# A hybrid mixer and mixture-of-experts layer on eight cores: half of each down matrix rewritten as bf16 ahead of the experts, x rows seven blocks ahead, three places for weight pieces

## The chip, the cores and the metric

The kernel is one launch on the eight cores of a Trainium2 chip. Each core works through its own part of the tokens and no core waits for another. The metric is the device time of the slowest core in microseconds (us). A profile is one execution; its page and the rows below are those of its slowest core, core 2.

## What is computed

The reference is one layer over x of 4 x 8192 tokens of 1024 elements. Cut to what matters:

```python
xn = rms_norm(h)
h = h + W_out[ mLSTM_heads(xn) ++ gMLP_groups(xn) ]        # causal in time, chunks of 64
# hierarchical mixture of experts: 32 experts, the best 2 for each token
hid = silu(xblk @ w_gate[e]) * (xblk @ w_up[e])            # xblk 128 x 1024, w_gate and w_up 1024 x 512
yb  = hid @ w_down[e]                                      # w_down 512 x 1024
h = h + segment_sum(yb * row_w)
return rms_norm(h, final_g)
```

All inputs are float32. Tokens are sorted by expert into blocks of 128 rows, and each block multiplies with one expert's three matrices. The matmuls of the kernel take bf16.

## The kernel before, in words

Each core has 4096 main tokens (`NT` = 32 tiles of 128) and 4096 tokens ahead of them that only feed the state of the mixer (32 tiles more). One program runs four stages after a setup of some 107 us.

- **The early stage**, steps T = 0 to 31, one tile each: normalise x, project the keys, take values, update the state. In each step VectorE also turns one piece of w_in or w_out into bf16 (`cast(T)`, line 1083, 32 pieces). SyncE loads the pieces into two places, `stage = h1b[0:2]`: in step T it issues an x tile (line 346) and then piece T + 2 (line 380), which waits until piece T is cast. SyncE works strictly in order, so a wait ahead of an x tile holds the pieces behind it back too.
- **The main stage**, T = 32 to 63 and a tail: the whole mixer, the residual (h1 is stored to `h1buf`, its normalised rows to `xn2lin`) and the routing. Here GpSimd does the rsqrts as add and power, first of x (lines 431 and 434), then after `convert` the one-hot rows of the routing (lines 453 and 454, from T = 43 on), then `rsy` for the output of the mixer (lines 475 and 478), then `rsh`. VectorE's y_out (line 1244) waits for `rsy`.
- **Converting, in both of these stages**: `convert(n)` (line 444) is one GpSimd DMA from HBM to HBM that rewrites 32 rows of the gate and up matrices, float32 to bf16, into `wgu_bf`: 1.05 MB read and 0.52 MB written. There is one in each early step and three in each main step, 128 in all. A convert waits until the eighth before it has landed (eight semaphores `wconv`).
- **The expert stage**: 95 blocks. `block_of(t)` deals them out as four streams of up to 24 blocks, and stream t % 4 keeps its expert's weights in place t % 4 of four (`wgu`, 2.10 MB; `wdn`, 1.05 MB). Where a block has the same expert as the one before in its stream, its row numbers lie out of bounds and the gather moves nothing, but it is issued all the same. TensorE's order in step t is gate(t+1) (line 1707), the transposes of hid(t), up(t+1) (line 1715), the transposes of x(t+2) (line 1696), down(t) (line 1733).
- All gathers and the scatter of the result are indirect DMAs of GpSimd, each with its own wait, in this order in step t: `load_gu(t+4)` (line 1608, from `wgu_bf`, after up(t)), `load_dn(t+3)` (line 1615, from float32 `w_dn` with a cast to bf16, after down(t-1)), `store_y(t-1)` (line 1628), `load_x(t+5)` (line 1621, six places `xs`). They all pass through one queue, in the order of issue.
- **The last stage**: 32 tiles read two y rows for each token and h1, add, normalise and store. Nothing but plain loads and stores of 512 KB.

## Time and profile before

| | |
|---|---|
| time, median of 3 runs | 2117.88 us (2110.16 to 2137.26) |
| the profiled execution | 2092.53 us, span of its slowest core 2091.0 us |
| spans of the eight cores | 2035.4 to 2091.0 us |
| TensorE matmul busy | 1459.5 us, 70% |
| VectorE busy | 1134.2 us, 54% |
| ScalarE busy | 885.3 us, 42% |
| GpSimd busy | 876.1 us, 42% |
| DMA packets | 388.59 MB moved, mean 186 GB/s |

The page says how long each engine was busy, not what set the pace. The stages have different limits, so they are read one by one. "DMA share" is the mean busy share of the core's 16 DMA engines, and the GB/s beside it counts the bytes written at the far end of a transfer: a convert counts 0.52 MB where HBM sees 1.57.

### The profile page before, as it was taken

What the parts mean: (1) busy time and instruction counts of PE and PEld (TensorE: products, weight loads), DVE (VectorE), ACT (ScalarE), POOL (GpSimd) and SP (SyncE); (2) the same over time, 40 slices, a digit from 0 to 9 for tenths busy, and PEclk for the clock granted to TensorE, in tenths of its full rate; (3) what the DMA queues carried; (4) which work ended last, traced back from release to release, by engine and by line L of the source; (5) the groups of instructions that cost most, each with busy time, mean ns of one, the idle gap of its engine ahead of it and who ended that gap; (6) DMA issues with size and microseconds to landing.
All of it is one profiled execution on the core that took longest, in us unless ns stands there. A gap on an engine that the chain in (4) does not pass through costs nothing.

```text
span 2091.0 us, 37449 instructions; the slowest of 8 cores (2035.4 to 2091.0 us)
## 1 busy us (share of the span) xinstructions
PE 1459.5 (70%) x9618; PEld 769.3 (37%) x9781; DVE 1134.2 (54%) x2591; ACT 885.3 (42%) x1530; POOL 876.1 (42%) x1055
## 2 busy tenths in 40 slices
PE   0588775799887877888685377868888899982000
PEld 0354442354444444444343133334444444440000
DVE  0587774788887878788666312212222222224576
ACT  3676653676756565555443022222223333331121
POOL 1132220234435454435453445445646555652234
PEclk9999896999999999999987689899999999996555
DMA  7379994478885656566674669899888599587997
GB/s 166 116 158 178 189 186 99 94 152 160 173 157 127 150 126 141 110 121 137 120 147 108 179 178 267 231 262 253 262 214 246 128 280 270 142 242 241 331 323 270
DMA packets 173802, 388.59 MB, mean 186 GB/s; under 512 B 92800, under 2 KB 93848, under 8 KB 164896
## 3 DMA queue, kind: packets, MB, share of 16 engines
q0 software_dynamic: 120832, 241.50, 51.8%
q1 hardware_dynamic: 43552, 119.53, 20.1%
q10 hardware_dynamic: 9216, 25.17, 3.1%
q8 instruction: 90, 1.47, 0.3%
q14 instruction: 112, 0.92, 0.2%
HBM read 677.10 MB, written 158.86 MB: 400 GB/s over the span
## 4 chain that ended last, share of the span: by engine, by line
PE 26%; DMA 18%; DVE 18%; issue 15%; POOL 8%; ACT 6%; SPq 3%; another core or an unknown queue 3%; DVEq 2%; ACTq 0%; POOLq 0%
PE pf L1707 6%; DMA xs<-xn2lin,x_i 6%; PE pf L1733 5%; PE pf L1715 5%; DVE cacc L1153 5%; DMA h1b<-w_in 3%; SPq L1592 2%; POOL rsy L478 2%; DMA hp<-h1buf 2%; DMA wbuf<-wgu_bf,woff_i 2%; PE ptr L1696 2%; DMA wbuf<-ytok 2%; DMA h1b<-w_out 2%; PE pf L535 1%
## 5 line engine op out<-in xcount | busy, mean ns | idle before, releaser
L1153 DVE SCALAR_TENSOR_TENSOR cacc<-pre,cw,cacc 128x512 f32<-128x512 f32 x288 | 217.1, 754 | 21.3 <-DVE cacc L1153 0.9
L1707 PE MATMUL pf<-wbuf,xsT 128*128 128x512 bf16 x729 | 190.8, 400 | 45.3 <-DMA wbuf<-wgu_bf,woff_i 22.3
L535 PE MATMUL pf<-wbuf 128*128 128x512 bf16 x732 | 190.7, 403 | 29.4 <-DVE nqa L1193 14.0
L1759 ACT COPY xsT<-ptr 128x1024 bf16<-128x1024 bf16 x95 | 96.1, 1012 | 262.0 <-PE ptr L1696 227.1
L1733 PE MATMUL pf<-wbuf,hidT 128*128 128x512 bf16 x728 | 184.9, 399 | 27.9 <-DVE hidT L1846 20.0
L1715 PE MATMUL pf<-wbuf,xsT 128*128 128x512 bf16 x759 | 183.1, 385 | 0.1
L1851 DVE COPY ysb<-pf 128x512 f32<-128x512 f32 x95 | 65.7, 692 | 201.1 <-PE pf L1733 182.6
L1754 ACT ACTIVATE eg<-pf 128x512 f32<-128x512 f32 x95 | 56.7, 597 | 262.0 <-PE pf L1707 183.4
L431 POOL TENSOR_SCALAR ssx<-ssx 128x1 f32<-128x1 f32 x64 | 22.0, 344 | 343.1 <-ACT junk L860 343.0
L1615 POOL DMA_INDIRECT wbuf<-w_dn,woff_i x95 | 94.8, 998 | 161.5 <-PE pf L1733 116.4
L1846 DVE COPY hidT<-ptr 128x512 bf16<-128x512 bf16 x95 | 40.3, 424 | 213.6 <-PE ptr L1722 123.1
L1608 POOL DMA_INDIRECT wbuf<-wgu_bf,woff_i x95 | 93.9, 989 | 128.3 <-issue 49.2
L1841 DVE TENSOR_TENSOR hid<-eg,pf 128x512 bf16<-128x512 f32 x95 | 65.3, 688 | 136.7 <-PE pf L1715 97.9
L878 ACT ACTIVATE sg<-cacc 128x512 f32<-128x512 f32 x96 | 60.4, 630 | 178.1 <-DVE cacc L1153 178.1
L1707 PEld LDWEIGHTS pf<-wbuf,xsT 128*128 128x128 bf16 x760 | 71.6, 101 | 158.4 <-issue 95.5
L718 PE MATMUL pf<-wbuf,yT 128*128 128x512 bf16 x505 | 124.0, 387 | 7.5 <-ACT yT L954 7.1
L431 POOL TENSOR_SCALAR ssh<-ssh 128x1 f32<-128x1 f32 x32 | 9.3, 291 | 283.4 <-ACT junk L977 283.4
L613 PE MATMUL pf<-wbuf 128*128 128x512 bf16 x498 | 124.4, 394 | 1.2 <-issue 0.2
L535 PEld LDWEIGHTS pf<-wbuf 128*128 128x128 bf16 x768 | 74.2, 103 | 118.3 <-issue 57.5
L1628 POOL DMA_INDIRECT ytok<-ysb,y_i x95 | 96.7, 1018 | 46.2 <-issue 29.8
L1621 POOL DMA_INDIRECT xs<-xn2lin,x_i x95 | 98.8, 1040 | 29.5 <-issue 26.2
L635 PE MATMUL pf<-wbuf 128*128 128x512 bf16 x242 | 72.7, 452 | 54.6 <-DVE h1b L1253 47.6
(311 smaller groups left out, 3321.5 us busy)
## 6 DMA issues: line engine op xcount, KB each, us to landing
wgu_bf<-w_gu POOLq DMA_DIRECT2D x128, 512.0 KB, 20.7
wbuf<-ytok SPq DMA_DIRECT2D x64, 512.0 KB, 20.0
h1b<-x_main SPq DMA_DIRECT2D x32, 512.0 KB, 12.2
h1buf<-h1b ACTq DMA_DIRECT2D x32, 512.0 KB, 5.4
hp<-h1buf SPq DMA_DIRECT2D x24, 512.0 KB, 13.4
out<-hp POOLq DMA_DIRECT2D x24, 512.0 KB, 8.8
xb<-x_main SPq DMA_DIRECT2D x19, 512.0 KB, 14.2
h1b<-w_in SPq DMA_DIRECT2D x16, 512.0 KB, 12.1
```

What stands on the lines that cost most here:

```text
L535: ins = e.matmul(out=Bq[k % 2][:], lhsT=wqk[:, kc, ch * 128:(ch + 1) * 128], rhs=xT[h % 3][:, kc, :], start=(kc == 0), stop=(kc == 7))
L613: ins = e.matmul(out=Bs[:], lhsT=x[:, kc, cols], rhs=wvo[:, kc, 0:512], start=(kc == 0), stop=(kc == 7))
L718: ins = e.matmul(out=bank[:], lhsT=yT[:, ec, :], rhs=wout[:, ec, half * 512:(half + 1) * 512], start=(ec == 0), stop=(ec == 7))
L1153: e.scalar_tensor_tensor(out=ca[:], in0=p[:, t:t + 512], scalar=cw[:, t, ch:ch + 1], in1=ca[:], op0=ALU.mult, op1=ALU.add).then_inc(s["con ...
L1608: e.indirect_dma_start(out=wgu[w], out_offset=None, in_=wgu_bf.ap(), in_offset=bass.IndirectOffsetOnAxis(ap=woff_i[:, b:b + 1], axis=0), b ...
L1615: e.indirect_dma_start(out=wdn[w], out_offset=None, in_=w_dn.ap(), in_offset=bass.IndirectOffsetOnAxis(ap=woff_i[:, b:b + 1], axis=0), bou ...
L1621: e.indirect_dma_start(out=xs[t % NXS][:], out_offset=None, in_=xn2lin.ap(), in_offset=bass.IndirectOffsetOnAxis(ap=x_i[:, b:b + 1], axis= ...
L1628: e.indirect_dma_start(out=ytok.ap(), out_offset=bass.IndirectOffsetOnAxis(ap=y_i[:, b:b + 1], axis=0), in_=ysb[t % NYS][:], in_offset=Non ...
L1707: ins = e.matmul(out=pf[w][:], lhsT=xsT[w][:, kc, :], rhs=wb[:, kc * 1024:kc * 1024 + 512], start=(kc == 0), stop=(kc == 7))
L1715: ins = e.matmul(out=pf[2 + w][:], lhsT=xsT[w][:, kc, :], rhs=wb[:, kc * 1024 + 512:(kc + 1) * 1024], start=(kc == 0), stop=(kc == 7))
L1733: ins = e.matmul(out=pf[4 + hf][:], lhsT=hidT[t % 2][:, fc * 128:(fc + 1) * 128], rhs=wb[:, fc * 1024 + hf * 512:fc * 1024 + (hf + 1) * 51 ...
L1759: e.copy(out=xsT[t % 2][:].rearrange("p c t -> p (c t)"), in_=ptr[0][:]).then_inc(s["xsT"], 1)
```

## The change

1. `w_dn` (4096 columns) is handed in as two tensors, `w_da` and `w_db`, of 2048 columns each. In each main step one new DMA, `convert_down(m)`, rewrites the 128 rows of expert m of `w_da` as bf16 in `wda_bf` (1.05 MB read, 0.52 MB written). It shares the eight `wconv` semaphores: 160 converts in place of 128.
2. `load_dn` becomes two gathers: the first half from `wda_bf` without a cast, the second from float32 `w_db` with one.
3. In the expert stage x rows are gathered seven blocks ahead in place of five, and ahead of `load_dn` and `store_y` in GpSimd's order. The places stay six, so the gather now waits for the transposes of x(t+1).
4. Weight pieces have three places (all of `h1b`) and are loaded three steps ahead. Since the third place holds the spatial weights in the setup, pieces 0 to 2 wait until these have been transposed (`wspT_pe`).

```diff
+            def convert_down(k):
+                nonlocal n
+                e.wait_ge(s[f"wconv{n % 8}"], 16 * (n // 8))
+                e.dma_start(out=wda_bf.ap()[k * 128:(k + 1) * 128, :], in_=w_da.ap()[k * 128:(k + 1) * 128, :]).then_inc(s[f"wconv{n % 8}"], 16)
+                n += 1
...
-                if T < NTA:
-                    convert(n)
-                    n += 1
+                if T < NTP:
+                    convert(T)
+                if is_main(T):
+                    convert(NTP + 3 * m)
+                    convert_down(m)
                 if m >= 11:
                     one_hot(m - 11)
...
                 e.wait_ge(s["kcast"], 8)
-                e.wait_ge(s["wcast"], max(0, i - 1))
-                e.dma_start(out=stage[i % 2][:, 0:n], in_=src).then_inc(s[f"ld_s{i % 2}"], 16)
+                e.wait_ge(s["wspT_pe"], 2)
+                e.wait_ge(s["wcast"], max(0, i - 2))
+                e.dma_start(out=h1b[i % 3][:, 0:n], in_=src).then_inc(s[f"ld_s{i % 3}"], 16)
...
-                if T + 2 < 32:
-                    load_piece(T + 2)
+                if T + 3 < 32:
+                    load_piece(T + 3)
...
-                e.indirect_dma_start(out=wdn[w], out_offset=None, in_=w_dn.ap(), in_offset=bass.IndirectOffsetOnAxis(ap=woff_i[:, b:b + 1], axis=0),
+                e.indirect_dma_start(out=wdn[w][:, 0:2048], out_offset=None, in_=wda_bf.ap(), in_offset=bass.IndirectOffsetOnAxis(ap=woff_i[:, b:b + 1], axis=0),
+                                     bounds_check=wbnd, oob_is_err=False).then_inc(ld_d(t)[0], 16)
+                e.indirect_dma_start(out=wdn[w][:, 2048:4096], out_offset=None, in_=w_db.ap(), in_offset=bass.IndirectOffsetOnAxis(ap=woff_i[:, b:b + 1], axis=0),
                                      bounds_check=wbnd, oob_is_err=False).then_inc(ld_d(t)[0], 16)
...
             for t in range(NBLK):
                 if t + 4 < NBLK:
                     load_gu(t + 4)
+                if t == 0:
+                    load_x(6)
+                if t + 7 < NBLK:
+                    load_x(t + 7)
                 if t + 3 < NBLK:
                     load_dn(t + 3)
                 if t:
                     store_y(t - 1)
-                if t + 5 < NBLK:
-                    load_x(t + 5)
```

On GpSimd, in the main step T = 44, the order before is this: the rsqrt of x, one convert, the four one-hot operations, `rsy`.

```order
L434 TENSOR_TENSOR rsx<-ssx,mhalf 128x1
L444 DMA wgu_bf<-w_gu 4x32x2048
L453 TENSOR_SCALAR bsp_f<-lane,pgf 128x128
L454 TENSOR_SCALAR bsp_d<-lane,dstf,tokv 128x128
L453 TENSOR_SCALAR wr_f<-lane,pgf 128x128
L454 TENSOR_SCALAR wr_f<-lane,dstf,tokv 128x128
L475 TENSOR_SCALAR ssy<-ssy 128x8
L478 TENSOR_TENSOR rsy1<-ssy,mhalf 128x12
```

In the changed kernel the same place on GpSimd has one DMA more, ahead of the one-hot operations:

```order
L439 TENSOR_TENSOR rsx<-ssx,mhalf 128x1
L456 DMA wgu_bf<-w_gu 4x32x2048
L450 DMA wda_bf<-w_da 16x16384
L466 TENSOR_SCALAR bsp_f<-lane,pgf 128x128
L467 TENSOR_SCALAR bsp_d<-lane,dstf,tokv 128x128
L466 TENSOR_SCALAR wr_f<-lane,pgf 128x128
L467 TENSOR_SCALAR wr_f<-lane,dstf,tokv 128x128
L489 TENSOR_SCALAR ssy<-ssy 128x8
L492 TENSOR_TENSOR rsy1<-ssy,mhalf 128x12
```

The new DMA stands between the rsqrt of x and everything that leads to `rsy`, and it is laid out as 16 runs of 16384 elements where a convert is 4 x 32 runs of 2048. In the expert stage GpSimd's queue before has four DMAs a block (here those of steps t = 1 and 2):

```order
L1608 DMA wbuf<-wgu_bf,woff_i 128x8192
L1615 DMA wbuf<-w_dn,woff_i 128x4096
L1628 DMA ytok<-ysb0,y_i 8192x1024
L1621 DMA xs0<-xn2lin,x_i 128x1024
L1608 DMA wbuf<-wgu_bf,woff_i 128x8192
L1615 DMA wbuf<-w_dn,woff_i 128x4096
```

And in the changed kernel, at the same steps, five:

```order
L1621 DMA wbuf<-wgu_bf,woff_i 128x8192
L1636 DMA xs2<-xn2lin,x_i 128x1024
L1628 DMA wbuf<-wda_bf,woff_i 128x2048
L1630 DMA wbuf<-w_db,woff_i 128x2048
L1643 DMA ytok<-ysb0,y_i 8192x1024
L1621 DMA wbuf<-wgu_bf,woff_i 128x8192
```

The x gather moved from last to second place, and the down matrix takes two issues.

## Rows read from the trace of the kernel before

**Rows 1.** Busy time by stage: stretch, length; PE, PEld, DVE, ACT, POOL; clock, DMA share, GB/s
```profile
107.00:400.00 293.00, 214.72 (x1630) 122.71 (x1647) 207.38 (x520) 173.62 (x302) 62.19 (x95) 0.87 0.77 154
400.00:1119.00 719.00, 591.67 (x4252) 320.75 (x4327) 568.62 (x1492) 415.30 (x785) 329.77 (x412) 0.95 0.70 139
1188.00:1896.00 708.00, 597.10 (x3340) 289.11 (x3401) 171.18 (x286) 200.18 (x284) 372.20 (x370) 0.95 0.83 226
```

**Rows 2.** Waits in the expert stage, 1188 to 1896 us: total, times, longest
```profile
PE ptr L1696 <- DMA xs<-xn2lin,x_i: 36.0, 12, 9.3
PE pf L1707 <- DMA wbuf<-wgu_bf,woff_i: 22.3, 8, 4.2
```

**Rows 3.** Three stretches of the expert stage, same columns as rows 1
```profile
1348.00:1419.00 71.00, 54.10 (x284) 25.51 (x289) 14.44 (x24) 16.85 (x25) 32.10 (x32) 0.90 1.01 268
...
1637.00:1665.00 28.00, 25.39 (x142) 12.33 (x145) 7.12 (x12) 8.52 (x13) 16.19 (x17) 0.94 0.30 90
1787.00:1826.00 39.00, 36.44 (x217) 18.05 (x220) 10.79 (x18) 13.27 (x19) 23.96 (x24) 1.00 0.37 112
```

**Rows 4.** Timeline of GpSimd, then of TensorE, in the expert stage: start, length, [idle before]
```profile
1502.15 0.99 POOL L1615 DMA_INDIRECT wbuf<-w_dn,woff_i  x1 [1.60 <-PE pf L1733]
...
1504.77 1.04 POOL L1621 DMA_INDIRECT xs<-xn2lin,x_i  x1 [0.30 <-PE pf L1715]
1506.12 0.98 POOL L1608 DMA_INDIRECT wbuf<-wgu_bf,woff_i  x1 [0.31 <-issue]
...
1494.87 1.89 PE L1707 MATMUL pf<-wbuf,xsT 128*128 128x512 bf16 x8 [0.48 <-ACT xsT L1759]
...
1500.77 1.89 PE L1707 MATMUL pf<-wbuf,xsT 128*128 128x512 bf16 x8
```

**Rows 5.** The middle of the early stage, same columns as rows 1
```profile
160.00:300.00 140.00, 109.81 (x851) 64.51 (x861) 103.75 (x266) 89.86 (x155) 34.47 (x54) 0.90 0.98 187
```

**Rows 6.** The casts of line 1083: their waits, the longest one, and SyncE ahead of it
```profile
  DMA h1b<-w_in: 16.1, 8
  DMA h1b<-w_out: 10.9, 2
...
320.96 0.75 DVE L1083 TENSOR_SCALAR wbuf<-h1b,gocol 128x1024 bf16<-128x1024 f32 x1 [8.68 <-DMA h1b<-w_out]
...
304.56 0.33 SPq L346 DMA_DIRECT2D plan_f<-x_main  x1
305.36 0.33 SPq L380 DMA_DIRECT2D h1b<-w_out  x1
```

**Rows 7.** Line 1140, once a step, in four windows: count, first and last start
```profile
L1140 DVE TENSOR_TENSOR ve<-pf,e_tm x18: 673/687/696, 160.7 to 296.8; 128x512 bf16<-128x512 f32 x18
L1140 DVE TENSOR_TENSOR ve<-pf,e_tm x11: 687/687/690, 400.4 to 598.4; 128x512 bf16<-128x512 f32 x11
L1140 DVE TENSOR_TENSOR ve<-pf,e_tm x13: 680/686/690, 623.5 to 926.3; 128x512 bf16<-128x512 f32 x13
L1140 DVE TENSOR_TENSOR ve<-pf,e_tm x8: 680/680/686, 948.2 to 1098.8; 128x512 bf16<-128x512 f32 x8
```

**Rows 8.** Part of the main stage, and part of the last stage, same columns
```profile
500.00:600.00 100.00, 88.85 (x672) 48.14 (x683) 85.95 (x219) 68.89 (x130) 40.01 (x53) 1.00 0.86 167
...
1900.00:2000.00 100.00, 0.00 (x0) 0.00 (x0) 55.10 (x44) 17.24 (x30) 28.23 (x44) 0.50 1.00 325
```

**Rows 9.** Waits around `rsy` in the whole span: total, times, longest
```profile
DVE ybuf L1244 <- POOL rsy L478: 52.6, 21, 5.1
POOL ssy L475 <- DVE ssy L1213: 35.8, 15, 7.0
```

**Rows 10.** Timeline of GpSimd in one main step: the issue of a convert
```profile
826.23 0.77 POOL L444 DMA_DIRECT2D wgu_bf<-w_gu  x1
```

**Rows 11.** The page: the queue of GpSimd's DMAs (packets, MB, share), and the converts
```profile
q0 software_dynamic: 120832, 241.50, 51.8%
...
wgu_bf<-w_gu POOLq DMA_DIRECT2D x128, 512.0 KB, 20.7
```

More of the change, by code:

```diff
@@ L427, in pool_a @@
             n_eps = 0
+            n = 0
             def rsqrt(out, ss, n, eps):
@@ L483, in pool_a @@
                 if is_main(T):
-                    for _ in range(2):
-                        convert(n)
-                        n += 1
+                    for i in range(1, 3):
+                        convert(NTP + 3 * m + i)
             one_hot(NT - 9)
-            assert n == 128 and n_eps == N_EPS
+            assert n == 160 and n_eps == N_EPS
         def one_hots(e, g, done, n):
@@ L1079, in cast @@
                 _, dst, col, n = piece(i)
-                e.wait_ge(s[f"ld_s{i % 2}"], 16 * (4 + i // 2 + 1))
+                e.wait_ge(s[f"ld_s{i % 3}"], 16 * ((4, 4, 1)[i % 3] + i // 3 + 1))
                 if i >= 24:
                     e.wait_ge(s["scaled"], 2)
-                e.tensor_scalar(out=dst, in0=stage[i % 2][:, 0:n], scalar1=col, scalar2=None, op0=ALU.mult).then_inc(s["wcast"], 1)
+                e.tensor_scalar(out=dst, in0=h1b[i % 3][:, 0:n], scalar1=col, scalar2=None, op0=ALU.mult).then_inc(s["wcast"], 1)
             def x_norm(t):
@@ L1631, in pool_b @@
             for i in range(8):
-                e.wait_ge(s[f"wconv{i}"], 16 * 16)
+                e.wait_ge(s[f"wconv{i}"], 16 * 20)
             e.wait_ge(s["plan_w"], 1)
@@ L1926 @@
     x = f("x")
+    dn = rows_dn(f("w_down")[0])
     com = {
```

31 lines of the change are left out of this document (18 added, 13 removed).

## Prediction, made before the changed kernel ran

> **What bounds the kernel now.** I read the busy time by stage first, then the waits of each stage, and last the timelines of the engines that are waited for. By stage [rows 1] there are 293 us of early stage, 719 of main stage and 708 of experts. The last stage, 195 us, is not touched. The reader is to see that no engine is busy all of the time anywhere, and that the DMA share differs: 0.77, 0.70 and 0.83 on the mean, but 0.98 in the middle of the early stage [rows 5] and 1.01 in part of the expert stage [rows 3].
>
> So the first question is what the chip gives when the DMA engines are full. In the last stage, where bytes moved are bytes at HBM, it is 325 GB/s at a share of 1.00 [rows 8]. In the early stage the page's 187 GB/s [rows 5] leave out half of what each convert reads. A step takes (296.8 - 160.7) / 17 = 8.0 us there [rows 7] and holds one convert, so 1.05 MB / 8.0 us = 131 GB/s come on top: 318. Two mixtures that have nothing in common give 318 and 325 GB/s a core. I take that as a ceiling of the memory which the cores share, about 325.
>
> *Experts.* TensorE waits there 36.0 us for x rows in 12 places and 22.3 us for gate and up matrices in 8 [rows 2]. In the stretch of 71 us at share 1.01 it does 284 matmuls, at 36 a block 7.9 blocks or 9 us each; in two stretches with a share of 0.30 and 0.37 it takes 28 / (142 / 36) = 7.1 and 39 / (217 / 36) = 6.5 us a block [rows 3]. Where nothing at all is in its way a block takes 5.90 us, 1494.87 to 1500.77 [rows 4]. So some 58 us are waits for transfers, and the light stretches run at 6.5 to 7.1.
>
> *Main stage.* Steps take (623.5 - 400.4) / 11 = 20.3 us up to T = 42, (948.2 - 623.5) / 13 = 25.0 us up to T = 55, and (1098.8 - 948.2) / 7 = 21.5 us after that [rows 7]. VectorE waits for `rsy` in 21 steps, GpSimd itself for the sums ahead of `rsy` in 15 [rows 9]: those 15 are the ones with slack. The 11 or so early main steps are among them, since the one-hot work starts later, and so about 17 of the 32 steps run through GpSimd.
>
> *Early stage.* The casts wait 16.1 + 10.9 = 27.0 us for their pieces, 8.68 of them in one place. There SyncE had issued the piece only at 305.36, behind an x tile at 304.56 that waited for its place [rows 6].
>
> **The change part by part.**
>
> *Three places for pieces.* The 8.68 us wait is one of order, and a piece issued a step earlier (8 us) and taking its turn ahead of that x tile ends it. The other 27.0 - 8.7 = 18.3 us lie where the DMA share is 0.98 [rows 5]: more pieces in flight add no bandwidth there. I take 3 of them. Sum: -12 us; bounds -4 (half of the one wait) and -27 (all). Pieces 0 to 2 now wait for the spatial transposes, still ahead of the first cast: nothing.
>
> *`convert_down`, its issue.* One more issue of 0.77 us [rows 10] on GpSimd between the rsqrt of x and `rsy`. Queued behind it are the one-hot operations, `rsy` and `rsh`, and VectorE's y_out waits for `rsy`. In the 17 steps without slack: 17 x 0.77 = 13 us. In the 15 others the slack is 35.8 / 15 = 2.4 us on the mean and hides it; with that cover gone it would cost 15 x 0.77 = 12 us more.
>
> *`convert_down`, its bytes.* A main step moves at HBM three converts of 1.57 MB, x, residual and h1 of 0.52 MB each and 0.26 MB of `xn2lin`: 6.55 MB, and with the fourth convert 8.13 MB. Row 500 to 600 has 167 GB/s moved, and 3 x 1.05 MB per 19.8 us more are read: 326 GB/s at a share of 0.86 [rows 8]. The steps up to T = 42 are thus at the ceiling already as the last stage gives it, or have 14% left (326 / 0.86 = 379) if the share is what counts. With 8.13 MB a step takes 25.0 us at 325 GB/s and 21.5 at 379, against 20.3. Some of that can be put off: a convert lands 20.7 us after its issue [rows 11], so about 3.5 of the eight are in flight and 4.5 more (7.1 MB, 20 us) may be, before GpSimd waits at `wconv`. So 11 steps cost 11 x 4.7 - 20 = 32 us at one end and nothing at the other. The trace does not show a fourth convert; I take the middle rate, 345 GB/s: 23.6 us a step, 11 x 3.3 - 20 = 16. From T = 43 to 55 a step of 25.8 us carries 8.13 MB at 315 GB/s and fits. From T = 56 on x is no longer read, 7.6 MB ask for 22.0 us at 345 and 23.4 at 325, against 21.5 + 0.8: 1 us, or 8. Sum with the issue: 13 + 16 + 1 = +30 us; bounds +13 (bandwidth costs nothing) and +53 (32 + 8 + 13).
>
> The Trainium skill speaks against putting the ceiling so low: HBM Reference, Specifications (TRN2), says that two cores share a domain of some 716 GB/s, so that each has about 358. At 358 a step of 8.13 MB would take 22.7 us, and the term 13 + 6 = 19 us in place of 30. No row of this trace holds 358 on a full set of DMA engines; 325 is what it shows.
>
> *The two gathers, their bytes.* By the page, GpSimd's queue moved 241.50 MB [rows 11]. Less 128 converts and 32 output tiles of 0.52 MB, and 8192 rows of x (2 KB) and y (4 KB), 107 MB are left; a gate and up gather with its down gather is 3.15 MB, so 34 of the 95 blocks load. Such a load reads 4.19 MB and after the change 3.67: 0.52 MB less, 1.6 us at 325 GB/s. It counts where the queue is what TensorE waits for, in 12 + 8 = 20 places [rows 2]: -32 us. Bounds: -10, a third of them; and -58, all the waits for transfers.
>
> *Their issues.* A gather occupies GpSimd for 1.0 us plus 0.30 before the next [rows 4]. Four make 5.25 us a block, five 6.55. TensorE's best is 5.90, but in the light stretches it takes 6.5 to 7.1 [rows 3], so GpSimd is just not the bound: it falls behind in single blocks and catches up in others, with the weights four blocks ahead as cover. I put 95 blocks at +4 us; with the cover gone, blocks of 5.90 become blocks of 6.55, 95 x 0.65 = 62.
>
> *x seven blocks ahead.* The 36.0 us of waits for x rows are waits for a queue that is full, with x at its end. x will no longer be late; the gate and up matrix will be, in the same blocks. By itself it gives nothing, or at most 20 us where a burst of loads is short. The new place costs no wait: x(t+1) is transposed right after up(t). Experts in all: -32 + 4 = -28 us.
>
> **Sum.** -12 + 30 - 28 = -10 us. The profiled execution had a span of 2091.0 us in a time of 2092.5, 25 below the median of the runs, 2117.88. Against that median: **2108 us**.
>
> **The rivals.**
>
> 1. *No ceiling at 325.* The DMA engines have 14% left in the busiest main steps [rows 8]. Then the main stage pays only the issues, +13, the pieces are loaded in time, -20, and the expert stage sheds most of its waits, -45. Sum -52: 2066 us. Against it stand the two full stretches of 318 and 325.
>
> 2. *The main stage becomes bound by bytes* (the other side). Place: GpSimd at `wconv`, in the steps up to T = 42 and after T = 55. Price: the whole 53 us. Such a ceiling gives the pieces only -8, and the experts -20 with slower bursts. Sum +25: 2143 us. It decides once the main stage pays more than the 40 us that the other two stages give back. For it speaks that 326 GB/s are drawn already; against it that 4.5 converts can be put off.
>
> 3. *GpSimd becomes the bound of the experts.* Its five DMAs take 6.55 us against the 5.90 of a clean block [rows 4]. If the light stretches then run at 7.3 in place of 6.8, 60 blocks cost 30 us, no gather is as early as before, and the stage gains nothing: -12 + 30 + 0 = +18: 2136 us. Against it: TensorE's own pace of 6.5 to 7.1.
>
> 4. *The halves are not cheaper.* Two short gathers could take as long as one long one. Then the stage gains only what x gives, -5, and pays the issues: -12 + 30 - 1 = +17, 2135 us. The trace has no bf16 gather of 4 KB rows of weights to show it.
>
> **How the numbers follow.** The forecast 0.48, rivals 1 to 4 with 0.17, 0.17, 0.12 and 0.06. The likeliest case's own range is 2090 to 2125, from rates of 379 and 325 in the main stage. All cases are held by 2066 to 2143; with the scatter of the runs I give 2070 to 2150, leaving out the lower part of rival 1. A measurement tells about 2% from no change, 42 us. Below 2076 lies most of rival 1: faster 0.15. Above 2160 only rival 2 together with part of 3: slower 0.10. Within 2%: 0.75.
>
> **What would show it.** In the changed profile: the 8.68 us wait of the cast gone, and the others in the early stage mostly still there; the main stage at 740 to 760 us in place of 719, with most of the gain in length before T = 43 and a DMA share above 0.95 there; GpSimd late at its converts; `rsy` later by 0.8 us in the steps after T = 43. In the expert stage the waits of the x transposes for their rows near 0, those for the gate and up matrix above 22 us, GpSimd busy over 5 us a block, the stage at about 680 us. The prediction is wrong if the main stage grows by less than 15 us or by more than 50, or if the experts lose less than 10 us.

## The result, and the profile after

The changed kernel took 2234.40 us (median of 10 runs, 2184.15 to 2287.07) against 2117.32 us for the kernel before: a ratio of 1.040, with a 95% interval of 1.033 to 1.048. It is slower by 4%, where 2108 us, no change that could be told, had been predicted. In some executions of every kernel, the one before too, two neighbouring cores take some 40 to 80 us more in the experts, or one die runs at a lower granted clock; the ratios leave these executions out (the two medians by themselves would give 1.055), and where stage times or counts below come from such a pair of cores the text says "disturbed pair". The profiled execution took 2206.4 us with a span of 2204.8 on core 3, against 2092.5 and 2091.0 before.

The spans of the cores come first, since they part into two groups here. Kernel after, all cores, span and granted clock:

```profile
core 0: 2156.8 us, clock 0.877
core 1: 2167.7 us, clock 0.881
core 2: 2170.1 us, clock 0.878
core 3: 2204.8 us, clock 0.869
core 4: 2065.9 us, clock 0.855
core 5: 2072.9 us, clock 0.854
core 6: 2066.6 us, clock 0.868
core 7: 2037.9 us, clock 0.865
```

Kernel before, the same view, three of its cores:

```profile
core 1: 2086.8 us, clock 0.884
...
core 3: 2076.6 us, clock 0.891
...
core 5: 2056.4 us, clock 0.885
```

Cores 4 to 7 take 2038 to 2073 us where they took 2035 to 2059: hardly more. Cores 0 to 3 take 2157 to 2205 where they took 2064 to 2091. The granted clock of TensorE does not explain it, as the slower four have the higher one. The busy time by stage of core 3 after (early, main, experts; columns as in rows 1):

```profile
106.00:370.00 264.00, 210.31 (x1638) 118.04 (x1635) 205.97 (x520) 172.97 (x301) 63.40 (x95) 0.92 0.93 170
370.00:1121.00 751.00, 599.88 (x4252) 320.72 (x4250) 557.23 (x1461) 407.91 (x774) 327.16 (x427) 0.92 0.99 149
1214.00:2006.00 792.00, 631.50 (x3406) 297.64 (x3403) 169.28 (x284) 200.26 (x284) 466.91 (x465) 0.91 0.70 206
```

And core 5 of the same execution, main stage and experts:

```profile
378.00:1133.00 755.00, 612.16 (x4264) 326.23 (x4262) 556.27 (x1460) 408.26 (x774) 325.13 (x427) 0.90 1.00 148
1226.00:1873.00 647.00, 588.03 (x3406) 285.95 (x3403) 170.81 (x285) 199.13 (x284) 466.99 (x465) 0.95 0.81 244
```

Core 5 before had for the same two stages:

```profile
392.00:1091.00 699.00, 587.63 (x4249) 316.58 (x4247) 556.40 (x1460) 406.49 (x774) 321.94 (x400) 0.95 0.63 139
1180.00:1861.00 681.00, 589.49 (x3404) 286.28 (x3402) 170.70 (x284) 198.86 (x284) 373.24 (x371) 0.95 0.85 231
```

Three things happened. From here on stages are measured on every core in one way: early, from the first start of the `ve` line to the 33rd; main, from there to the 64th; experts, from the first gate matmul to the end of the last down matmul.

- **Early:** 291 to 296 us before (289 on core 5), 264 to 273 after, on all cores: 26 us won on the mean, 28 on the slowest core.
- **Main:** 698 to 702 us before, 738 to 755 after, on all cores: about 47 us lost. The DMA share is 0.97 to 1.00 over the stage on all cores [rows 1 had 0.70 on core 2].
- **Experts:** 687 to 707 us before on cores 0 to 3, 750 to 792 after; 651 to 682 before on cores 4 to 7, 641 to 664 after. One die loses 50 to 100 us; on the other three cores win 11 to 35 and one loses 4.

Where does core 3 wait in the experts? Its waits after, from 1214 to 2006 us (total, times, longest):

```profile
ACT xsT L1777 <- remote: 205.0, 47, 8.3
...
DVE ysb L1869 <- remote: 118.1, 33, 6.7
...
PE pf L1725 <- ACT xsT L1777: 90.9, 38, 6.4
...
DVE hid L1859 <- remote: 82.6, 26, 23.8
```

And core 5, from 1226 to 1873 us:

```profile
ACT eg L1772 <- PE pf L1725: 260.6, 95, 10.4
DVE hidT L1864 <- PE ptr L1740: 188.0, 91, 9.6
ACT xsT L1777 <- PE ptr L1714: 163.1, 88, 3.0
...
PE pf L1725 <- DMA wbuf<-wgu_bf,woff_i: 48.7, 13, 6.3
```

The kernel before had for TensorE's gate matmul, on core 2 in the experts:

```profile
PE pf L1707 <- ACT xsT L1759: 15.0, 13, 3.8
```

"Remote" is no other core here: no core of this kernel sends anything to another. It is the name that the profile gives when a wait ends at a time at which no instruction that could have ended it is recorded as ending. On core 5 each wait ends with the TensorE instruction it waits for; on core 3 a good part end microseconds later. This row decided the case, and the waits for transfers [rows 2] had drawn my eye away from it: TensorE's wait for x rows is gone on both, and core 3 has one wait of 4.0 us for gate and up rows, but 47 waits for nothing visible in front of one copy. They reach TensorE in turn: its gate matmul waits 90.9 us for that copy, against 15.0 before.

The main stage's rows after, waits in the whole span, and the landing times on the page:

```profile
DVE ybuf L1257 <- POOL rsy L492: 90.1, 26, 9.9
POOL wgu_bf L456 <- DMA wgu_bf<-w_gu: 51.7, 10, 12.1
POOL wda_bf L450 <- DMA wda_bf<-w_da: 23.2, 6, 5.2
```
```profile
q0 software_dynamic: 135536, 261.46, 60.7%
...
wgu_bf<-w_gu POOLq DMA_DIRECT2D x128, 512.0 KB, 36.1
...
wda_bf<-w_da POOLq DMA_DIRECT2D x32, 512.0 KB, 40.5
```

A convert lands 36.1 us after its issue in place of 20.7 [rows 11]. GpSimd waits for a landing at `wconv`, which it did nowhere before: 14.8 us in four places of the early stage and the rest in the main stage and its tail, 46.7 us of it in eight places between 471 and 612 us. VectorE's wait for `rsy` grows from 52.6 to 90.1 us [rows 9].

### The profile page after: what moved, and what is told of

Read it like the earlier page. It is cut to its first block, busy times and chain, and to the rows that moved or that the text cites. A ratio compares the mean times of both kernels' runs of the same rounds, so it can differ in the third digit from the quotient of the medians.

```text
span 2204.8 us, 37803 instructions; the slowest of 8 cores (2037.9 to 2204.8 us)
## 1 busy us (share of the span) xinstructions
PE 1510.1 (68%) x9781; PEld 781.0 (35%) x9781; DVE 1131.5 (51%) x2591; ACT 885.1 (40%) x1530; POOL 979.8 (44%) x1182
## 4 chain that ended last, share of the span: by engine, by line
PE 26%; issue 16%; DVE 15%; DMA 12%; another core or an unknown queue 10%; POOL 9%; ACT 8%; SPq 2%; DVEq 1%; ACTq 0%; POOLq 0%
PE pf L1725 8%; PE pf L1733 5%; DVE cacc L1166 4%; PE pf L1751 4%; DMA wda_bf<-w_da 4%; POOL rsy L492 3%; DMA hp<-h1buf 2%; DMA wbuf<-ytok 2%; ACT xsT L1777 2%; PE pf L548 1%; PE ptr L1714 1%; SPq L1605 1%; PE pf L648 1%; DMA wbuf<-wgu_bf,woff_i 1%
## 5 line engine op out<-in xcount | busy, mean ns | idle before, releaser
L1725 PE MATMUL pf<-wbuf,xsT 128*128 128x512 bf16 x760 | 215.1, 434 | 119.5 <-ACT xsT L1777 90.9
L548 PE MATMUL pf<-wbuf 128*128 128x512 bf16 x768 | 202.0, 411 | 27.1 <-DVE nqa L1206 15.7
L1751 PE MATMUL pf<-wbuf,hidT 128*128 128x512 bf16 x760 | 191.4, 398 | 36.5 <-issue 18.1
L1733 PE MATMUL pf<-wbuf,xsT 128*128 128x512 bf16 x760 | 191.9, 398 | 0.0
L1621 POOL DMA_INDIRECT wbuf<-wgu_bf,woff_i x95 | 97.2, 1024 | 167.6 <-PE ptr L1714 59.2
L648 PE MATMUL pf<-wbuf 128*128 128x512 bf16 x256 | 79.0, 465 | 72.5 <-DVE h1b L1266 66.3
L626 PE MATMUL pf<-wbuf 128*128 128x512 bf16 x512 | 124.9, 388 | 0.0
L1628 POOL DMA_INDIRECT wbuf<-wda_bf,woff_i x95 | 95.1, 1001 | 60.8 <-issue 25.8
L456 POOL DMA_DIRECT2D wgu_bf<-w_gu x128 | 97.8, 764 | 54.4 <-DMA wgu_bf<-w_gu 51.7
## 6 DMA issues: line engine op xcount, KB each, us to landing
wgu_bf<-w_gu POOLq DMA_DIRECT2D x128, 512.0 KB, 36.1
```

The costliest lines, as they stand in the source:

```text
L456: e.dma_start(out=wgu_bf.ap()[i * 32:(i + 1) * 32, :].rearrange("r (c x) -> c r x", c=4), in_=w_gu.ap()[i * 32:(i + 1) * 32, :].rearrange( ...
L548: ins = e.matmul(out=Bq[k % 2][:], lhsT=wqk[:, kc, ch * 128:(ch + 1) * 128], rhs=xT[h % 3][:, kc, :], start=(kc == 0), stop=(kc == 7))
L626: ins = e.matmul(out=Bs[:], lhsT=x[:, kc, cols], rhs=wvo[:, kc, 0:512], start=(kc == 0), stop=(kc == 7))
L648: ins = e.matmul(out=Bv[:], lhsT=x[:, kc, cols], rhs=wuv[:, kc, 512:1024], start=(kc == 0), stop=(kc == 7))
L1621: e.indirect_dma_start(out=wgu[w], out_offset=None, in_=wgu_bf.ap(), in_offset=bass.IndirectOffsetOnAxis(ap=woff_i[:, b:b + 1], axis=0), b ...
L1725: ins = e.matmul(out=pf[w][:], lhsT=xsT[w][:, kc, :], rhs=wb[:, kc * 1024:kc * 1024 + 512], start=(kc == 0), stop=(kc == 7))
```

## The experiments

The theory after this reading: (a) the main stage pays for bytes; (b) the experts of one die pay for the fifth indirect DMA a block. Rivals: the new order of x, the layout of the conversion, its issue alone, GpSimd's time as a plain bound, the bf16 source. The runs below were made in four groups, each on one chip, and which die shows late waits differs (cores 0 to 3 above and in two of the groups, cores 4 to 7 in the other two); it is called the late die, the other the quiet die. Stage times are compared with those of the kernel before above unless another run is named; the time of the kernel before was measured again on each chip.

To count late waits I took the four hand-offs from TensorE in each block (gate to the SiLU, x transposes to the copy, hidden transposes to the copy, down to the copy), 380 a core, and counted those in which the receiving engine, though free, started over 1 us after TensorE's last recorded end. Before: 31, 61, 57 and 80 on cores 0 to 3, none on cores 4 to 7. After: 120, 121, 124, 117, and none. TensorE's clock is not behind them: from 3 us ahead of the hand-off on, the granted clock is 0.99 on the mean for the late ones of core 3 after, and 0.88 for its others.

### Each part alone

**Three places for pieces alone.** The edits to `load_piece` and `cast` from the change, nothing else.

```diff
-                e.wait_ge(s["wcast"], max(0, i - 1))
-                e.dma_start(out=stage[i % 2][:, 0:n], in_=src).then_inc(s[f"ld_s{i % 2}"], 16)
+                e.wait_ge(s["wspT_pe"], 2)
+                e.wait_ge(s["wcast"], max(0, i - 2))
+                e.dma_start(out=h1b[i % 3][:, 0:n], in_=src).then_inc(s[f"ld_s{i % 3}"], 16)
```

> The kernel before with three places for weight pieces alone (down weights gathered as one f32 row, x rows five blocks ahead as before). The cast waits are the whole gain of this part: the stretch from the first step to step 32 (L1140 in the kernel before) should fall from about 292 to 265 us on every core, the main stage stays at 698 to 702, the experts as before, so 27 us or a ratio of 0.987 (0.980 to 0.993). If x seven blocks ahead had carried part of the gain seen with both (ratio 0.982), this one stands 10 us above that. Rival, the early stage's gain is only moved into the main stage: main about 725, ratio 1.00.

Measured: 2065.69 us, ratio 0.984 (0.971 to 0.997); early 263 to 265 us, main 698 to 701, experts 683 to 718 on the late die and 649 to 675 on the quiet one. The early stage keeps its 27 us and the main stage does not pay for them.

**x seven blocks ahead alone.** Only the places of `load_x`.

```diff
+                if t + 7 < NBLK:
+                    load_x(t + 7)
...
-                if t + 5 < NBLK:
-                    load_x(t + 5)
```

> The kernel before with the x rows gathered seven blocks ahead, alone. Theory: the waits of TensorE for x rows (36 us in 12 waits on the slowest core) go, but the time they took is taken up by the next gather in the same queue, so experts within 8 us of before, ratio 0.993 to 1.003. Rival 'x order': it carries the 10 us by which the kernel with both parts was ahead of 27 us, ratio 0.985 to 0.992.

Measured: 2133.70 us beside 2141.57 for the kernel before on the same chip, no interval; experts 687 and 697 us on the two undisturbed cores of the late die, 640 to 675 on the quiet one: as before. From the other side, the changed kernel with x five blocks ahead:

> The changed kernel with x gathered five blocks ahead and last in the order, as before. Theory 'fifth DMA': nothing changes on cores 0 to 3 (expert stage 750 to 790 us, late semaphores about 100 us); on cores 4 to 7 the waits for x rows come back, some 20 us. Rival 'x order': cores 0 to 3 go back to about 700 us and the whole is 60 to 90 us faster than the changed kernel.

It took 2244.32 us, experts 767 to 822 on the late die, where the changed kernel took 750 to 792. So the order of x is not the loss, and by itself it gives no gain that these runs could tell.

**Pieces and x, with the down rows gathered as before.** The changed kernel without `convert_down` and with one f32 gather of the down rows.

```diff
-                    convert_down(m)
...
-                e.indirect_dma_start(out=wdn[w][:, 0:2048], out_offset=None, in_=wda_bf.ap(), in_offset=bass.IndirectOffsetOnAxis(ap=woff_i[:, b:b + 1], axis=0),
-                e.indirect_dma_start(out=wdn[w][:, 2048:4096], out_offset=None, in_=w_db.ap(), in_offset=bass.IndirectOffsetOnAxis(ap=woff_i[:, b:b + 1], axis=0),
+                e.indirect_dma_start(out=wdn[w], out_offset=None, in_=w_dn.ap(), in_offset=bass.IndirectOffsetOnAxis(ap=woff_i[:, b:b + 1], axis=0),
```

> The changed kernel without convert_down, its down matrix gathered whole from float32 as before: what stays of the change is x seven blocks ahead and the three places for pieces. Theory 'bytes' (the main stage is paid in HBM bytes, 315 to 325 GB/s a core): the early stage keeps its 264 us (before 293), the main stage from the first to the last step goes back from 750 to about 700 us, and the whole is 25 to 45 us faster than before. Theory 'fifth DMA' (the late semaphores of cores 0 to 3 come from five gathers and stores a block in place of four): the lateness of the x copies falls back from over 100 us to about 30 us a core on cores 0 to 3. Rival 'x order' (they come from the x gather being early): it stays over 100 us and these cores' expert stage stays at 750 to 790 us.

Measured: 2086.06 us against 2144.41 before on the same chip, ratio 0.982 (0.974 to 0.989); early 263 to 266, main 697 to 701, experts 693 and 699 us on the two cores of the late die that are not a disturbed pair (48 late hand-offs each). It beats both kernels; the loss of the change lies wholly in the bf16 half of the down rows, its conversion and its second gather.

### The main stage

**The conversions alone**, unused, in the kernel before; then with 4 KB elements in place of 32 KB; then of an eighth of the rows.

```diff
+                    convert_down(m)
```
```diff
-                e.dma_start(out=wda_bf.ap()[k * 128:(k + 1) * 128, :], in_=w_da.ap()[k * 128:(k + 1) * 128, :])
+                e.dma_start(out=wda_bf.ap()[k * 128:(k + 1) * 128, :].rearrange("(a b) x -> b a x", b=8), in_=w_da.ap()[k * 128:(k + 1) * 128, :].rearrange("(a b) x -> b a x", b=8))
```
```diff
-                e.dma_start(out=wda_bf.ap()[k * 128:(k + 1) * 128, :], in_=w_da.ap()[k * 128:(k + 1) * 128, :])
+                e.dma_start(out=wda_bf.ap()[k * 16:(k + 1) * 16, :], in_=w_da.ap()[k * 16:(k + 1) * 16, :])
```

> The kernel before with convert_down added and its result not used: gathers as before. Theory 'bytes': the main stage from first to last step grows from 700 to about 750 us at a DMA share of 1.0, on all eight cores, the rest stays; 45 to 55 us slower in all. Rival 'issue on GpSimd alone': 32 issues of 0.53 us give 10 to 17 us. The expert stage should be as before on both dies, or else the converting and not the gathers is what cores 0 to 3 pay for.

> The kernel before with the 32 down conversions of the main stage added (their result unused), written in elements of one row (4 KB of bf16) in place of sixteen elements of 32 KB. With the 32 KB elements the main stage took 735 to 746 us, before 698 to 702, and an element took 4.27 us where the shortest took 2.43. Theory 'bytes': the same 1.5 MB read and written a conversion meet the same ceiling, main 730 to 745 us, ratio about 1.02. Rival 'element size': long elements hold each DMA engine and make the queue's other work wait, short ones do not: main 705 to 720 us, ratio 1.00 to 1.01.

> The kernel before with the 32 down conversions of the main stage issued as before but of 16 rows in place of 128 (an eighth of the bytes), so that GpSimd's issues and waits on the conversions' semaphores stay and most bytes go. Theory 'bytes': main stage 700 to 706 us, ratio 0.995 to 1.005. Rival 'issue alone': main stage 710 to 715 us as the issues (17 on the path of 0.77 us) are worth 13 us, ratio 1.006.

Measured: main 735 to 746 us in the first, 737 to 752 in the second, 704 to 708 in the third, against 698 to 702 before. Times 2186.90 us beside 2144.41 for the kernel before on the same chip, then 2196.94 and 2126.09 beside 2141.57; the third has a ratio of 1.000 (0.995 to 1.004), the first two have no interval. The experts, whose gathers are as before, take 708 and 724 us in the first and 716 and 721 in the second on the undisturbed cores of the late die, and 647 to 682 on the quiet one: far from the 750 to 792 of the changed kernel, if somewhat above the 687 to 707 before. Core 3 in the main stage, first, second, third:

```profile
398.00:1143.00 745.00, 604.08 (x4246) 322.73 (x4245) 555.83 (x1459) 406.63 (x772) 329.79 (x431) 0.92 0.97 151
```
```profile
398.00:1141.00 743.00, 602.25 (x4248) 320.62 (x4247) 556.46 (x1460) 406.70 (x773) 331.45 (x429) 0.93 0.97 151
```
```profile
400.00:1106.00 706.00, 588.26 (x4244) 316.35 (x4242) 556.73 (x1461) 406.38 (x773) 332.05 (x432) 0.95 0.75 141
```

The same number of issues on GpSimd costs 5 us when they move little and some 40 to 45 when they move 1.5 MB each, in either layout. So bytes are the cause; the issue is worth the 5 us, and the size of the elements nothing that shows.

### The experts

**Two halves in f32**, in the kernel before (no conversion, same bytes as before, five DMAs a block):

```diff
-                e.indirect_dma_start(out=wdn[w], out_offset=None, in_=w_dn.ap(), in_offset=bass.IndirectOffsetOnAxis(ap=woff_i[:, b:b + 1], axis=0),
+                e.indirect_dma_start(out=wdn[w][:, 0:2048], out_offset=None, in_=w_da.ap(), in_offset=bass.IndirectOffsetOnAxis(ap=woff_i[:, b:b + 1], axis=0),
+                e.indirect_dma_start(out=wdn[w][:, 2048:4096], out_offset=None, in_=w_db.ap(), in_offset=bass.IndirectOffsetOnAxis(ap=woff_i[:, b:b + 1], axis=0),
```

> The kernel before with its down gather issued as two halves, both from float32: the same bytes, one indirect DMA a block more, nothing else. Theory 'fifth DMA': the expert stage of cores 0 to 3 grows from about 700 to 760 us and more, late semaphores rise from about 30 to about 100 us a core, cores 4 to 7 grow by 5 to 20 us; the whole is 3 to 4% slower. Rival 'GpSimd as the bound': all eight cores grow alike, by (6.55 - 5.90) us a block at most, 62 us. Rival 'x order' or 'bf16 source': within 10 us of before.

Measured: 2207.02 us beside 2144.41; experts 776 to 813 us on the late die (110 to 129 late hand-offs), 678 to 692 on the quiet one (0 to 4). Between the medians of the four cores that is 98 us more than before on the late die and 13 on the quiet one. GpSimd as a plain bound would have cost both alike.

**A fifth DMA that moves nothing**: all its indices out of bounds, its target a scratch tile.

```diff
+                e.indirect_dma_start(out=aside[w][:], out_offset=None, in_=w_dn.ap().rearrange("r (a b) -> (r a) b", b=16), in_offset=bass.IndirectOffsetOnAxis(ap=nowhere[:], axis=0),
+                                     bounds_check=wbnd, oob_is_err=False).then_inc(ld_d(t)[0], 16)
```

> The kernel before with a fifth indirect DMA a block whose 128 indices all lie out of bounds: it moves no data (its destination is a scratch tile), so GpSimd has 1.28 us more of issuing a block and the DMA engines 128 empty 4-byte packets. Theory 'GpSimd's queue': with five issues a block (6.4 us of the 5.9 us that TensorE needs) GpSimd can no longer make up what it loses when semaphores come late on cores 0 to 3: their experts go from 687 to 707 us to 770 to 810, cores 4 to 7 stay within 20 us, ratio 1.025 to 1.045, as with the f32 halves. Rival 'data in halves': the smaller packets or the second completion of the down rows cost, not the count of DMAs: experts on cores 0 to 3 within 15 us of before, ratio 0.995 to 1.01.

Measured: 2241.93 us beside 2103.22; experts 766 to 810 us on the late die (117 to 128 late), 665 to 704 on the quiet one (none). Against three places for pieces, which was measured on the same chip, the medians are 86 us higher on the late die and 22 on the quiet one. The data play no part in the large loss. A hand-off of core 7 in this run, the timeline of one block (start, length, [idle before]):

```profile
1799.61 0.61 PE L1702 MATMUL ptr<-ident_b,xs 128*128 128x128 bf16 x8
1799.88 1.01 POOL L1632 DMA_INDIRECT ytok<-ysb,y_i  x1 [0.93 <-issue]
...
1800.37 1.01 ACT L1765 COPY xsT<-ptr 128x1024 bf16<-128x1024 bf16 x1 [1.79 <-PE ptr L1702]
1801.16 1.04 POOL L1625 DMA_INDIRECT xs<-xn2lin,x_i  x1 [0.27 <-issue]
...
1804.99 0.99 POOL L1619 DMA_INDIRECT aside<-w_dn,nowhere  x1 [0.27 <-issue]
...
1805.52 0.61 PE L1702 MATMUL ptr<-ident_b,xs 128*128 128x128 bf16 x8
...
1806.25 1.01 POOL L1632 DMA_INDIRECT ytok<-ysb,y_i  x1 [0.27 <-issue]
...
1807.54 1.04 POOL L1625 DMA_INDIRECT xs<-xn2lin,x_i  x1 [0.27 <-issue]
...
1811.92 1.01 ACT L1765 COPY xsT<-ptr 128x1024 bf16<-128x1024 bf16 x1 [7.44 <-remote]
```

The transposes of the first block end at 1800.22 and the copy starts at 1800.37, 0.15 us later. Those of the next end at 1806.13 and the copy starts at 1811.92: 5.8 us later. From 1799.88 to 1807.54 us GpSimd issued seven DMAs with 0.27 us from the end of one to the start of the next. The granted clock was 1.00 all this time.

**Three indirect DMAs**: x rows loaded by SyncE's queue with a plain DMA, in the kernel before and in the changed one. This leaves out the gather by index, so the rows are those of the wrong tokens and the result is not that of the reference; the bytes are the same.

```diff
-                e.indirect_dma_start(out=xs[t % NXS][:], out_offset=None, in_=xn2lin.ap(), in_offset=bass.IndirectOffsetOnAxis(ap=x_i[:, b:b + 1], axis=0),
+                e.dma_start(out=xs[t % NXS][:], in_=xn2lin.ap()[t % NT * 128:(t % NT + 1) * 128, :]).then_inc(ld_xs(t)[0], 16)
```

> The kernel before with the x rows of a block loaded by SyncE's queue with a plain DMA of 128 neighbouring rows (the wrong tokens: the gather by index is left out, the bytes are at least the same), so GpSimd issues three indirect DMAs a block and not four. Theory 'GpSimd's queue': 1.28 us less a block on GpSimd lets cores 0 to 3 catch up sooner: experts 650 to 675 us there (before 687 to 707), ratio 0.97 to 0.985. Rival 'data in halves' or a bound by bytes: same bytes, no change beyond 10 us, ratio 0.995 to 1.01.

> The changed kernel with the x rows of a block loaded by SyncE's queue with a plain DMA (the gather of x by index is left out, the rows are the wrong tokens), so four indirect DMAs a block on GpSimd in place of five. Theory 'GpSimd's queue': the cores of the die that shows late semaphores take 680 to 715 us for the experts (changed kernel 750 to 792), those of the other 640 to 665; main stage 738 to 755, early 264 to 273: ratio 0.99 to 1.015. Rival 'bf16 source' or 'data in halves': the late die stays above 745 us, ratio 1.03 or more.

Measured for the first: 2068.86 us, ratio 0.992 (0.987 to 0.997); experts 648 to 675 us on all eight cores, 4 late hand-offs on the eight together. A ratio of 0.97 to 0.985 had been expected. The kernel gains less than its experts do, as the first gate matmul comes some 7 us later after the main stage on the median of the cores (96 us after the last start of the `ve` line, 88 before). For the second: 2101.95 us, ratio 0.995 (0.990 to 1.001); experts 685 and 689 us on the undisturbed cores of the late die, 636 to 656 on the quiet one; 68 to 76 late hand-offs. Back at four indirect DMAs, the changed kernel's experts on the late die take 67 us less (median of the four cores, 768 to 701). Core 7 in the experts, with the fifth DMA that moves nothing, then with three indirect DMAs:

```profile
1181.00:1991.00 810.00, 629.05 (x3410) 296.78 (x3407) 168.76 (x284) 201.58 (x284) 465.65 (x464) 0.90 0.74 205
```
```profile
1202.00:1871.00 669.00, 588.94 (x3404) 286.11 (x3402) 170.47 (x284) 199.88 (x284) 279.87 (x277) 0.95 0.93 256
```

The DMA engines are fuller with three (share 0.93 against 0.74), and one hand-off is late in place of 118. So it is not full DMA engines that make them late.

**All computed, four DMAs.** The changed kernel with the bf16 half laid behind the gate and up rows in one DRAM tensor, and one gather for both.

```diff
-                e.indirect_dma_start(out=wgu[w], out_offset=None, in_=wgu_bf.ap(), in_offset=bass.IndirectOffsetOnAxis(ap=woff_i[:, b:b + 1], axis=0),
+                e.indirect_dma_start(out=wga[w], out_offset=None, in_=wall_bf.ap(), in_offset=bass.IndirectOffsetOnAxis(ap=woff_i[:, b:b + 1], axis=0),
...
-                e.indirect_dma_start(out=wdn[w][:, 0:2048], out_offset=None, in_=wda_bf.ap(), in_offset=bass.IndirectOffsetOnAxis(ap=woff_i[:, b:b + 1], axis=0),
```

> The changed kernel with its bf16 half of the down rows laid behind the gate and up rows in one DRAM tensor, so that one gather brings both: the same bytes, four indirect DMAs a block in place of five. Theory 'GpSimd's queue': experts on cores 0 to 3 fall from 750 to 792 us to 670 to 700, cores 4 to 7 650 to 670; the main stage stays at 738 to 755 us and the early one at 264 to 273: in all a ratio of 0.99 to 1.01 to the kernel before. Rival 'data in halves' or the bf16 source itself as the cause: experts on cores 0 to 3 stay over 740 us and the ratio at 1.03 to 1.045.

Measured: 2157.37 us, ratio 1.020 (1.007 to 1.033): half of the loss is back, the rest not. The profiled execution has a disturbed pair (780 and 792 us; the others of the late die 712 and 752, with 78 and 90 late hand-offs); the quiet die took 673 to 685, more than the 641 to 664 of the changed kernel, most likely since the joined gather must wait for the down matmuls (197.2 us in all on core 0). The expectation of 670 to 700 is missed. The number of DMAs is thus not all of it, which led to the next group.

**Pauses.** On the sixteen cores of the late dies (before, changed, two f32 halves, fifth DMA without data), I sorted the hand-offs that fall while GpSimd issues by the longest pause among its last four issues. With none over 0.5 us, 60 to 76% are over 1 us late (1515 hand-offs); with one over 1 us among them, 3 to 6% (1929). That is a correlation: it does not say whether GpSimd's time counts, or its issuing back to back. The test adds time to GpSimd and breaks the runs:

```diff
                 if t:
+                    e.wait_ge(s['setup_pool'], SETUP_POOL + NXS + 2 * t - 2)
+                    e.memset(plan_f[:, 0:768], 0.0).then_inc(s['setup_pool'], 1)
                     store_y(t - 1)
                 if t + 5 < NBLK:
                     load_x(t + 5)
+                if t:
+                    e.wait_ge(s['setup_pool'], SETUP_POOL + NXS + 2 * t - 1)
+                    e.memset(plan_f[:, 0:768], 0.0).then_inc(s['setup_pool'], 1)
```

> The kernel before with two pauses of GpSimd a block in the experts: a memset of 128x768 f32 into a tile that nothing reads any more, once after the down gather and once after the x gather (some 0.8 us each with what lies around it). GpSimd then needs 4 x 1.28 + 2 x 0.85 = 6.8 us a block, more than the 6.4 with a fifth DMA, but never issues more than two DMAs in a row. Theory 'back to back': TensorE's semaphores are on time on all cores, experts 650 to 700 us on both dies, ratio 0.98 to 1.005. Rival 'GpSimd's time': the late die takes 790 to 850 us for the experts, as with the fifth DMA (766 to 813) or more, ratio 1.03 to 1.06.

> Three places for weight pieces, and one pause of GpSimd a block (memset of 128x768 f32 between the down gather and the store of y): 5.95 us a block on GpSimd, at most four DMAs in a row. Theory 'back to back': fewer late semaphores than with no pause, experts on the late die 660 to 695 us (683 to 718 without), ratio 0.970 to 0.985. Rival 'GpSimd's time': the experts on the late die 700 us or more, ratio 0.985 or more.

> Three places for weight pieces, and two short pauses a block (memset of 128x512 f32 each, 0.53 us and some 0.3 around it): 6.4 us a block on GpSimd, at most two DMAs in a row, pauses of 0.85 us. Theory 'back to back': semaphores on time, experts 650 to 690 us on all cores, ratio 0.970 to 0.983. Rival 'GpSimd's time': as the fifth DMA without data, 766 to 810 us on the late die, ratio 1.02 or more. If only pauses over 1 us help, semaphores are late in part of the hand-offs and the experts lie between the two.

> Three places for weight pieces alone, again, on the same chip as the two versions with pauses: ratio 0.984 as before (0.975 to 0.992), experts 683 to 718 us on the late die.

Measured: the kernel before with two pauses, 2092.93 us, ratio 0.999 (0.996 to 1.002); experts 675 and 685 us on two cores of the late die (1 and 7 late hand-offs), 722 and 749 on the disturbed pair (76 and 69), 668 to 702 on the quiet die. Its core 7:

```profile
1189.00:1938.00 749.00, 614.90 (x3405) 293.15 (x3402) 169.39 (x285) 200.18 (x284) 515.51 (x558) 0.92 0.81 222
```

GpSimd is busy for 515.5 us there against 465.7 with the fifth DMA without data, and yet the experts take 749 us against 810 even on the worst core. So GpSimd's time is not what costs the 86 to 98 us. With three places for pieces: one pause 2056.95 us, ratio 0.985 (0.975 to 0.994), 17 to 77 late, experts 662 to 693 on the late die; two short pauses 2053.66, 0.983 (0.976 to 0.990), 0 to 60 late, 657 to 691; no pause 2065.83, 0.987 (0.979 to 0.995), 57 to 77 late, 680 to 732 with a disturbed pair. The pauses lower the count of late hand-offs in part only, the quiet die pays for them (652 to 686 in place of 648 to 674 with two), and the three ratios cannot be told apart: the pauses show what costs the time, and win none.

## Why the prediction was wrong, point by point

**Three places for pieces: mis-sized, -12 predicted, -27 measured.** The mechanism was right, but the step "more pieces in flight add no bandwidth there" failed. On core 3 all waits of the casts for pieces are gone but 0.2 us. The stretch of rows 5, 160 to 300 us, reads after (core 3):

```profile
160.00:300.00 140.00, 113.52 (x968) 65.97 (x966) 116.96 (x298) 95.53 (x164) 38.87 (x59) 0.96 1.01 191
```

968 matmuls against 851 in the same time at nearly the same DMA share (1.01 to 0.98) and GB/s (191 to 187). In these 140 us SyncE's queue, which brings pieces and x, moved 18.25 MB on core 3 after in place of 16.70 on core 2 before, and GpSimd's, which holds the converts alone, 8.31 in place of 9.33. A convert issued there lands after 54.0 us in place of 25.8 (41.1 with three places alone), and hardly anything waits for it. So the engines stayed as full, but the transfers that nobody waits for came later: a share near 1 did not mean that the casts had to wait. The upper bound of 27 was the value.

**`convert_down`, its issue: 13 predicted, 5 measured** by the conversions of an eighth of the rows. One such issue takes GpSimd 0.52 us, not the 0.77 of a convert, which makes 9 us of the 13. There VectorE's wait for `rsy` grows by those 5 us (54.3 to 59.2 on core 3), and 14 steps have slack in place of 15; why the other steps do not pay in full stays open.

**`convert_down`, its bytes: 17 predicted, about 42 measured** (the stage's 47 less the 5 of the issue; 36 by the conversions alone). Steps after, up to T = 43, up to T = 55, and the rest (core 3; count, first and last start):

```profile
L1153 DVE TENSOR_TENSOR ve<-pf,e_tm x12: 686/687/690, 370.4 to 636.1; 128x512 bf16<-128x512 f32 x12
```
```profile
L1153 DVE TENSOR_TENSOR ve<-pf,e_tm x12: 680/687/689, 661.5 to 943.8; 128x512 bf16<-128x512 f32 x12
```
```profile
L1153 DVE TENSOR_TENSOR ve<-pf,e_tm x8: 679/682/690, 965.6 to 1120.8; 128x512 bf16<-128x512 f32 x8
```

That is (661.5 - 370.4) / 12 = 24.3 us a step against 20.7 in the same twelve steps before (20.3 in the first eleven), (965.6 - 661.5) / 12 = 25.3 against 25.0, and (1120.8 - 965.6) / 7 = 22.2 against 21.5. The lengths were foreseen well (23.6, 25.8 and 22.3 at the middle rate); 8.13 MB in 24.3 us are 335 GB/s, between the ends of 325 and 379. What failed is the "- 20" of the backlog: the 4.5 conversions that could be put off brought nothing. The second group of steps holds a share near 1 too and leaves no room in which to take them up, and GpSimd came to wait at `wconv` within the first group already, 46.7 us in eight places. Without that term the step's own figures give 11 x 3.3 = 36 us. This is rival 2's mechanism, which had a chance of 0.17, at 47 of its 53 us; the prediction's own sign of being wrong, more than 50 us in this stage, is met by the slowest core (698 to 750) and just missed by the mean.

The Trainium skill, HBM Reference, Specifications (TRN2), gives about 358 GB/s a core where both of a pair stream. Where all eight cores are in the last stage, 1900 to 2000 us before, each moves 323 to 328 GB/s, less than that; a main step shows 335. But the prediction's sentence that no row of the trace holds 358 was read on core 2 alone. Core 4 before, which comes to its last stage first:

```profile
1850.00:1900.00 50.00, 0.00 (x0) 0.00 (x0) 32.42 (x26) 10.28 (x18) 20.75 (x23) 0.50 0.98 364
```

Core 5, which ends its experts at 1861 us, moves 250 GB/s in that stretch at a share of 0.77. With the conversions in short elements, core 4 holds 359 GB/s at a share of 1.00 from 1890 to 1990 us, beside 227 on core 5. So 325 is what a core gets when the others stream too, not a ceiling of its own.

**The gathers' bytes: -32 predicted, -27 and -47 on two quiet cores.** On the quiet die the experts fell from 651 to 682 us to 641 to 664, 15 us on the median (667 to 652). That is the sum of fewer bytes and a fifth issue. Two runs on one chip have the fifth issue both: with two f32 halves cores 4 and 5 took 678 and 692 us, with the bf16 half (the changed kernel, x five ahead) 652 and 645, so 27 and 47 less. These are two cores of one execution each, so the size is rough; the term itself was right.

**Their issues: +4 predicted, +13 to +22 on the quiet die, +86 to +98 on the late die. The step that failed is "GpSimd is just not the bound: it falls behind in single blocks and catches up in others", with "the weights four blocks ahead as cover".** Already on the quiet die a fifth issue costs three to five times the 4 us (medians of two f32 halves against before, and of the fifth DMA without data against three places for pieces). On the late die it costs more than the 62 us that the prediction gave for its cover gone. There it closes the pauses between the runs of issues, and TensorE's hand-offs come late, 110 to 130 of 380 by more than 1 us, most of them by 1 to 6. The cover helps nothing against a hand-off between TensorE and ScalarE in the middle of a block. Rival 3 had the right place and a wrong mechanism and price (30 us). The trace of before held the clue: "remote" waits on cores 0 to 3 and none on cores 4 to 7, and I had read only the slowest core.

**x seven ahead: 0 predicted, 0 measured.** The waits for x rows went, and nothing came of it, as foreseen. Rival 4 (halves not cheaper) fell: with five issues on both sides the bf16 half is 27 and 47 us ahead.

**The sum**, core 3 after against core 2 before, the slowest of each: -28 early, +52 main, +4 to the first gate, +85 experts (707 to 792): +113, against a span 113.8 us longer. The prediction had -12, +30 and -28.

## What to carry to other kernels

Look at all cores before trusting the slowest one's waits: a wait that ends "remote" in a kernel without any traffic between cores says that a hand-off came late, and it was the plainest sign of the largest cost here. Cost an extra indirect DMA on GpSimd not by its microsecond alone but by what it does to the pauses between issues, and split a gather only if another one goes. And when a stage already draws what the last stage shows with all cores streaming, added bytes are paid in full; a queue's depth puts off nothing if no lighter stretch follows. A full set of DMA engines does not yet say that the transfers somebody waits for could not come sooner: look which of them nobody waits for.

## What the runs showed of the hardware that was not expected

- On one die in each group of runs, TensorE's hand-offs to ScalarE and VectorE come late, most by 1 to 6 us, in step with the density of GpSimd's DMA issues: 0 to 2 of 380 hand-offs over 1 us late with three indirect DMAs a block, 31 to 95 with four (kernel before and three places for pieces; up to 118 in a disturbed pair), 110 to 130 with five. On the other die they number 0 to 4 with the same program and the same issues, except in two executions (pieces with x seven ahead, and the changed kernel with x five ahead) in which its cores 6 and 7 had 37 to 82. Pauses lower the number; why only one die, and what its cores share, no run says.
- Whether the semaphore is late or TensorE itself is, stays open. The granted clock is at its upper level there (1.00 in the block shown, 0.97 to 0.99 on the mean ahead of the late hand-offs of the five cores looked at, before, after and with the fifth DMA without data), so if TensorE is held up, it is not by its clock. The Trainium skill, Perfetto Trace Analysis, Tensor Engine Instruction (MATMUL, LD_WEIGHTS), says that a matmul's profiled end is estimated from its size, and that the semaphore goes out only once PSUM has acknowledged the bytes. A TensorE that was held up would thus look just as these rows do.
- An indirect DMA occupies GpSimd for the same time whether it moves data or not: 0.99 us with no row in bounds, 0.99 for the down rows, 1.04 for x. This agrees with the same page, DMA Instruction — SWDGE (GPSIMD), by which the profiled time there ends with the writing of the descriptors.
- Not tried: fewer indirect DMAs in a kernel that computes everything, for instance by storing y in order and gathering it in the last stage. The fastest versions that compute everything are those with three places for pieces, 0.982 to 0.987 of the kernel before.
